# Three small operations from ScalarE to VectorE, and a new spread of the convolution taps, in a two-layer hybrid decoder step

## The edit

Three operations of the decode attention go from ScalarE to VectorE: the negation of tail with its bias (step 17), the scaling of the decode probabilities sd by the reciprocal of their sum, and the spread p_new (step 19). Two of the four biased copies go from step 19 to step 20 of VectorE, ahead of that step's maxima. The taps are spread anew: of the 31, 22 stood in steps 12 to 16 and now 19 do; step 17 keeps four, steps 18 and 19 have three each (two and three before), and two are done in step 20.

```diff
-TAPS = {12: (0, 4), 13: (4, 10), 15: (10, 16), 16: (16, 22), 17: (22, 26), 18: (26, 28), 19: (28, 31)}
+TAPS = {12: (0, 4), 13: (4, 9), 15: (9, 15), 16: (15, 19), 17: (19, 23), 18: (23, 26), 19: (26, 29), 20: (29, 31)}
...
                 if n == 17:
-                    after(l, d_ct=2)
-                    act.activation(tail[:, :], tail[:, :], ACT.Identity, bias=dstat[:, 0:1], scale=-1.0).then_inc(*sig("d_ct"))
                     after(l, b_og=3)
...
                     act.activation(sd[:, :], sd[:, :], ACT.Exp, bias=dstat[:, 1:2], accum_out=dstat[:, 2:3]).then_inc(*sig("d_dex"))
-                    after(l, d_dri=1)
-                    act.activation(sd[:, :], sd[:, :], ACT.Copy, scale=dstat[:, 3:4]).then_inc(*sig("d_dp"))
-                    after(l, d_dp=1)
-                    act.activation(p_new[:, :], const("dec", TD), ACT.Copy, scale=sd[:, TP:TP + 1]).then_inc(*sig("d_dp"))
...
                     dve.tensor_tensor(dstat[:, 0:1], tail[:, TP - 1:TP], lfn[:, :], ALU.add).then_inc(*sig("d_ct"))
+                    after(l, d_ct=2)
+                    dve.tensor_scalar(tail[:, :], tail[:, :], -1.0, dstat[:, 0:1], ALU.mult, ALU.add).then_inc(*sig("d_ct"))
...
                     dve.reciprocal(dstat[:, 3:4], dstat[:, 2:3]).then_inc(*sig("d_dri"))
-                    for h in range(H):
-                        biased(l, h)
+                    after(l, d_dri=1)
+                    dve.tensor_scalar(sd[:, :], sd[:, :], dstat[:, 3:4], None, ALU.mult).then_inc(*sig("d_dp"))
+                    after(l, d_dp=1)
+                    dve.tensor_scalar(p_new[:, :], const("dec", TD), sd[:, TP:TP + 1], None, ALU.mult).then_inc(*sig("d_dp"))
                     after(l, b_sg=1)
                     dve.tensor_tensor(sg[:, :, :], sg[:, :, :], proj[:, BG:BG + 2, :], ALU.mult).then_inc(*sig("b_gs"))
+                if n in (19, 20):
+                    for h in (2 * (n - 19), 2 * (n - 19) + 1):
+                        biased(l, h)
                 if n == 20:
```

## What the kernel has to compute

```python
def causal_depthwise(xpad, w):            # group A: 31 taps per channel
    c = xpad.shape[-1]
    return lax.conv_general_dilated(xpad, w.astype(xpad.dtype)[:, None, :], window_strides=(1,),
                                    padding='VALID', dimension_numbers=('NWC', 'WIO', 'NWC'),
                                    feature_group_count=c)

def fox_decode(q, k, v, logf, k_past, v_past, logf_past):     # group D, the 8 decode rows
    ...
    c_past = jnp.cumsum(logf_past.astype(F32), axis=1)
    c_new = jnp.cumsum(logf, axis=1).transpose(0, 2, 1)
    tail = (c_past[:, -1:] - c_past).transpose(0, 2, 1)
    bias_past = c_new[..., :, None] + tail[:, :, None, :]
    ...
    s_past = jnp.einsum('bthd,bshd->bhts', q, k_past.astype(q.dtype)).astype(F32) * scale + bias_past
    s_new = jnp.einsum('bthd,bshd->bhts', q, k).astype(F32) * scale + bias_new
    ...
    p = jax.nn.softmax(jnp.concatenate([s_past, s_new], axis=-1), axis=-1).astype(v.dtype)
    o = (jnp.einsum('bhts,bshd->bthd', p[..., :p_len], v_past.astype(v.dtype))
         + jnp.einsum('bhts,bshd->bthd', p[..., p_len:], v))

def decoder_layer(x, lw, conv_a_buf, gla_state, conv_c_buf, fox_past):
    ...
    p_all = u @ w_in
    ya, buf_a = conformer_conv(p_all[..., OFF_A:OFF_B], conv_a_buf, a_cw, a_cb, a_lg, a_lb)
    ...
    y = jnp.concatenate([ya, yb, yc, yd], axis=-1) @ w_out
```

## Where the time went without the edit

| | before |
|---|---|
| runs, us | 1069.39, 1069.44, 1069.60; median 1069.44 |
| profiled execution: time, span, us | 1069.6, 1067.8 |
| granted TensorE clock, mean | 0.999 |
| TensorE matmul busy, us | 1048.1 (98%) |
| VectorE busy, us | 689.8 (65%) |
| ScalarE busy, us | 571.1 (53%) |
| GpSimd busy, us | 270.8 (25%) |
| 280 to 290 us: TensorE, VectorE, ScalarE busy, us | 10.00, 9.90, 4.99 |
| 290 to 300 us: the same | 10.00, 9.77, 7.21 |
| 300 to 312 us: the same | 11.13, 11.65, 6.05 |

### Its profile

How to read it: one execution, slowest core, us unless ns; L and a number is a source line. 1 busy time by engine, 2 the same in 40 slices (tenths; PEclk the granted TensorE clock), 3 DMA queues, 4 the chain that set the end, 5 groups by cost and what they waited for, 6 DMA issues and landing times. The chain is left out here.

```text
span 1067.8 us, 24171 instructions
## 1 busy us (share of the span) xinstructions
PE 1048.1 (98%) x8956; PEld 1019.6 (95%) x8956; DVE 689.8 (65%) x1029; ACT 571.1 (53%) x969; POOL 270.8 (25%) x338
## 2 busy tenths in 40 slices
PE   6999999999999999999999999999999999999997
PEld 5999999998989999999999999999989999999997
DVE  5666644499986666654476666446999776666443
ACT  5544454477467544454475444546665765444542
POOL 3222220113505222220142222103054232222200
PEclk9999999999999999999999999999999999999999
DMA  7665667443735665656636565764536356565561
GB/s 260 210 182 179 186 207 241 150 142 98 234 92 193 196 180 177 188 169 184 189 122 201 176 192 179 234 198 121 177 103 213 109 175 221 177 189 173 172 188 45
DMA packets 63746, 187.42 MB, mean 176 GB/s; under 512 B 9258, under 2 KB 19506, under 8 KB 63538
## 3 DMA queue, kind: packets, MB, share of 16 engines
q1 hardware_dynamic: 63666, 186.31, 56.3%
HBM read 182.90 MB, written 3.38 MB: 174 GB/s over the span
## 5 line engine op out<-in xcount | busy, mean ns | idle before, releaser
L313 DVE TENSOR_TENSOR w_lo<-raw,w_hi 128x1024 fp32r<-128x1024 f32 (+1 forms) x316 | 411.7, 1308 | 326.8 <-ACT w_hi L303 326.7
L303 ACT ACTIVATE w_hi<-raw 128x1024 fp32r<-128x1024 f32 x336 | 344.4, 1030 | 244.7 <-PE ub L347 170.9
L345 PE MATMUL ub<-hg_hi,w_hi 128*128 128x264 f32 x960 | 276.6, 288 | 0.0
L346 PE MATMUL ub<-hg_lo,w_hi 128*128 128x264 f32 x960 | 272.1, 283 | 0.0
L347 PE MATMUL ub<-hg_hi,w_lo 128*128 128x264 f32 x960 | 271.8, 283 | 0.0
L345 PE MATMUL ub<-act_hi,w_hi 128*128 128x264 f32 x704 | 200.5, 285 | 0.0
L347 PE MATMUL ub<-act_hi,w_lo 128*128 128x264 f32 x704 | 200.0, 284 | 0.0
L346 PE MATMUL ub<-act_lo,w_hi 128*128 128x264 f32 x704 | 199.1, 283 | 0.0
L345 PE MATMUL quad<-hg_hi,w_hi 128*128 128x264 f32 x688 | 196.4, 285 | 0.0
L346 PE MATMUL quad<-hg_lo,w_hi 128*128 128x264 f32 x688 | 194.9, 283 | 0.0
L347 PE MATMUL quad<-hg_hi,w_lo 128*128 128x264 f32 x688 | 194.8, 283 | 0.0
(11 more groups left out here) (250 smaller groups left out, 1308.4 us busy)
## 6 DMA issues: line engine op xcount, KB each, us to landing
raw<-in_w_gu SPq DMA_DIRECT2D x176, 512.0 KB, 4.0
raw<-in_w_dn SPq DMA_DIRECT2D x64, 512.0 KB, 4.0
raw<-in_w_in SPq DMA_DIRECT2D x44, 512.0 KB, 3.7
raw<-in_w_dn SPq DMA_DIRECT2D x32, 384.0 KB, 3.6
raw<-in_w_out SPq DMA_DIRECT2D x16, 512.0 KB, 3.7
pages<-in_cache_k SPq DMA_DIRECT2D x32, 128.0 KB, 3.2
pages<-in_cache_v SPq DMA_DIRECT2D x32, 128.0 KB, 3.1
con<-in_con SPq DMA_DIRECT2D x1, 1192.0 KB
```

Of the source, the lines that this page charges most:

```text
L303: eng.activation(w_hi[:, slot, 0:w], raw[:, slot, 0:w], ACT.Copy).then_inc(*sig("hi_ready", reps))
L313: eng.tensor_tensor(w_lo[:, slot, 0:w], raw[:, slot, 0:w], w_hi[:, slot, 0:w].bitcast(F32), ALU.subtract)\
L345: eng.matmul(out, a_hi, x_hi[:, k0 + k, :], start=(first and k == 0), stop=False)
L346: eng.matmul(out, a_hi, x_lo[:, k0 + k, :], start=False, stop=False)
```

## A guess before measuring

VectorE was taken to set the pace in mixer units 17 to 24: taps 2.4 + moved operations 0.8 = 3.2 us a layer, 6.4 us in two, so 1069.4 + 6.4 = 1075.8 us, range 1073.8 to 1077.2.

## Measured

Run time went up by 0.76%.

The changed kernel took 1078.0 us (median of 4 runs, 1076.91 to 1078.21) against 1069.45 us for the kernel before: a ratio of 1.0076, with a 95% interval of 1.0063 to 1.0087. It is slower, as forecast, by 8.5 us where 6.4 us were forecast; the time lies 0.8 us above the range. Over all 29 recorded executions the changed kernel took 1076.49 to 1078.40 us, with a median of 1077.5 us. The profiled execution took 1077.43 us with a span of 1075.6 us, 7.8 us more than before, at nearly the same granted clock (0.998, and 0.999 before).

What follows compares the result with a forecast made beforehand.

Steps and rivals of the forecast that it cites:

- VectorE is the chain of this stretch: Mixer units 17 to 24: VectorE sets the pace, no idle time listed from 277.90 to 313.62; its delays reach TensorE in full.
- convolution taps taken from steps ahead of that last wait buy nothing: Ahead of 277.90 taps fall from 22 to 19, six instructions fewer, which only lengthens VectorE's 0.77 us wait for TensorE.
- six tap instructions behind it cost 2.4 us a layer: Behind VectorE's last wait for TensorE, six more tap instructions at 0.39 us each add 2.4 us in each layer.
- the way to no loss that the forecast named: Rival: ScalarE's own order sets TensorE's 0.5 and 0.3 us waits, slack hides moved taps; about 1069.4 us; within 0.2% 0.06.
- the split of the biased copies adds nothing: Splitting VectorE's four biased copies adds no time, though TensorE will now wait for them ahead of the transposes.
- ScalarE's freed time is off the path: The ScalarE time freed by moving three operations to VectorE is not on the path, so it gains nothing.
- the three operations cost 0.8 us a layer on VectorE: Sign and bias of tail, scaling of sd, and p_new, moved from ScalarE, add 0.8 us in each layer, with overlap.
- The forecast's price of 0.35 us: Time of a comparable VectorE tensor_scalar of 128x256, used to price the operations moved from ScalarE.

## Afterwards

### Why the direction was right and the size was not

The main cause of the slowdown is the length of VectorE's own program behind its last wait for TensorE in the input projection (unit 16 of its 24 weight matrices, 277.8 us in the first layer). From there VectorE runs without listed idle time until it waits 1.01 us for ScalarE just ahead of the output projection, before and after the change alike. This stretch grew by 3.7 us in each layer (35.72 to 39.43 us in the first, 35.71 to 39.40 us in the second), 7.4 of the 7.8 us by which the profiled span grew.

That VectorE is the chain of this stretch, though busy only 65% of the span: right, except that the timeline does list the 1.01 us of idle time at the end, where the forecast read none. With the same work put in another order, so that TensorE's two new waits vanished, the kernel took 1078.27 us, and TensorE waited 5.4 us for an evacuation (VectorE's move of a finished product out of PSUM) instead of 5.8 us at the transposes behind the biased copies and at the convolution's sum. In the order tried it was not the place of the work that cost the time but its amount.

That convolution taps taken from steps ahead of that last wait buy nothing, as VectorE only waits longer there: right. The wait grew from 0.77 to 2.38 us, and VectorE started the next evacuation at 277.76 instead of 277.90 us. The 1.61 us are the price of four of the six instructions, those that stood right in front of it; the two from an earlier step do not show at this wait.

That six tap instructions behind it cost 2.4 us a layer: right. By the start times they cost 0.78 + 1.57 = 2.35 us, and the new table of taps alone made the kernel 1074.3 us, 4.3 us more than the kernel before beside it. So the way to no loss that the forecast named, that slack ahead of TensorE hides the moved taps, did not hold.

That the split of the biased copies adds nothing: right within 0.13 us a layer. That ScalarE's freed time is off the path: borne out by its longer idle time before the square that waits for VectorE's centring, 5.51 us instead of 3.54.

That the three operations cost 0.8 us a layer on VectorE: this is the step that failed, a term of the right sign that was sized too small. In the first layer tail added 1.42 us, and the reciprocal, sd and p_new 1.04 us, 2.46 us together. The forecast had no term for what gave part of it back: two products of the decode rows' convolution (a_dec with its weights), which the change does not touch, fell by 1.09 us. The net is about 1.4 us a layer, and that it was no more was luck of timing. The three operations alone made the kernel 3.6 us slower.

The forecast's price of 0.35 us was read from a row of the kernel before at 297 us, when GpSimd had no instruction running. In the steps where tail and sd now stand GpSimd computes the rests of weights: in the changed kernel tail came 0.06 us after GpSimd began a piece of 1.28 us and ended some 0.15 us after it, in 1.38 us. With GpSimd's pieces cut to a quarter tail took 0.35 and 0.55 us, sd 0.36 us, and the kernel 1074.93 us instead of 1078.0. There the three operations added 1.02 us to VectorE's queue in the first layer (0.38 us for tail, 0.64 us for the reciprocal, sd and p_new), so 1.4 of the 2.46 us were waiting for GpSimd, and the price without waiting was itself 0.2 us above 0.8. In the run with the operations alone, the scaling of sd took 1.48 us in one layer, beside a GpSimd row, and 0.36 us in the other, where p_new behind it took 1.14 us instead of 0.23.

The Trainium skill, "SBUF — State Buffer", section "SBUF: two separate sides", states a rule that fits: VectorE and GpSimd arbitrate for one pair of ports by an exclusive lock held for the whole instruction, which VectorE needs for an operation in a two-port mode, or for one with two SBUF inputs when the GpSimd operation reads SBUF. The traces agree for two SBUF inputs: the products of a_dec took 0.73 us when free and 1.81 us beside GpSimd, while the taps, with one input in PSUM, kept their pace of about 0.40 us an instruction beside GpSimd's row at 281.85 us in the changed kernel. Tail and sd, with one SBUF input, were held up as the rule has it for a two-port mode. No row names their mode; the same kind of operation when free takes 0.12 us more for 256 columns than for 8 (0.35 and 0.23 us), and a tensor_tensor 0.25 us more (0.42 and 0.17 us), which fits a mode of twice the pace.

Of the 2.1 us by which the forecast fell short, about 1.0 us lies in the two stretches and comes from this term. Another 0.4 us of the span lies outside them; 0.3 us of that is the first wait for the inputs (8.8 to 9.1 us). The last 0.7 us is the difference between the growth of the timed medians (8.5 us) and that of the profiled spans (7.8 us). What sets it stays open; the changed kernel's executions lie 1.9 us apart (1076.49 to 1078.40 us).

### What to carry to other kernels

Before work is moved from one engine to another, find in the timeline the last place where the receiving engine waits: here what was taken off in front of that place only lengthened the wait, and what was added behind it moved the end in full, though the engine was busy only 65% of the span. Price a moved VectorE operation by a row that has the same operands and the same neighbours on GpSimd. In these profiles a wait for GpSimd shows in no list of waits and as no idle time, only as a longer duration of the instruction, so a min and a max of one line that lie far apart (356 and 1481 ns) are a sign of it. Sum it over the whole stretch: when one instruction escapes the wait, another may meet it. A new wait of TensorE is not yet a cause; change the order, and see whether the time goes or only the name of the wait.

### What the runs showed of the hardware

An SBUF-to-SBUF tensor_scalar of 128x256 f32 on VectorE took 1.38 us when it started 0.06 us after a GpSimd tensor_tensor of 128x512 began, and 0.35 us when it started 0.26 us before one (in the kernel with the same work in another order). With GpSimd's operation cut to 128 columns it took 0.55 us at the same 0.06 us. Products with two SBUF inputs (two of 128x248) took 0.73 us alone, 1.81 us beside GpSimd in the kernel before, and up to 2.23 us in the kernel with the new table of taps alone; so the kernel before paid this wait too, at another instruction.
